# Nine split panel buffers, output panels one tile later, and a new order at the block boundaries of a transformer on one core

## The chip, the cores and the metric

The kernel runs on one core of a Trainium2 chip, as one program in one launch. The metric is the device time of that launch in microseconds. The kernel before takes 1075.33 us, the median of three runs (1075.19 to 1076.16). The engines' names in the profile: PE is TensorE, PEld its weight load, DVE VectorE, ACT ScalarE, POOL GpSimd, SP SyncE, which here only issues DMAs.

## The reference

The input is x, 256 tokens by 1024, in float32. Two layers and a second block follow each other. All weights are float32 and are read once.

```
# layer 0: mixer = gmlp, layer 1: mixer = differential attention
y = mixer(rmsnorm(h, norm_g[layer, 0]))
h = h + rmsnorm(y, norm_g[layer, 1])
y = conv_ffn(rmsnorm(h, norm_g[layer, 2]))
h = h + rmsnorm(y, norm_g[layer, 3])
# conv_ffn: causal convolution of 3 taps over tokens, then gelu
hh = causal_dwconv(x @ w_up, conv_w, conv_b)
g, u = hh[..., :2816], hh[..., 2816:]
return (gelu(g) * u) @ w_down
# second block
x = x + 0.5 * swiglu(rms_norm(x, ffn1_norm), w_gate, w_up, w_down)
u = rms_norm(x, mix_norm) @ w_in           # MLA heads and MoBA heads, 8 each
x = x + concat([mla(u), moba(u)]) @ w_out
x = x + 0.5 * swiglu(rms_norm(x, ffn2_norm), w_gate2, w_up2, w_down2)
return rms_norm(x, final_norm)
```

## The kernel before

Every product is made in three: a float32 operand is split into a high part (rounded to fp32r) and a low part (the rest), and high x high, low x high and high x low are added in PSUM. The weights come as 352 panels of 128 x 1024 in the order in which they are used. A panel n is loaded by SP into one of RAWS = 5 buffers `raw`; ACT makes its high part (`s.copy` in `upto`, L442) and DVE its low part (`upto`, L855), each into one of RING = 8 buffers `WH` and `WL`. ACT may write a high part when PE has used panel n - 8 (semaphore `used`); DVE waits for the high part (`hi`), PE for the low part (`lo`, in `ready`), or in `wide_tile` first for the high part alone. The order in which ACT and DVE do panels beside their other work is written by hand: `upto(n)` makes all panels up to n, and in an FFN `share` divides a lead of RING panels over a step.

The stages are GMLP (24 panels), FFN0 (66), DIFF (32), FFN1, FFN2 (66 each), MIX (32) and FFN3 (66), at `STARTS`; between two stages lies a boundary b = 1 to 6, and after FFN3 the final norm. Boundaries 1 to 4 have a norm of y before it is added (`POST`).

An FFN has NF = 22 hidden tiles. Tiles 0 and 1 are made with tokens in rows from four panels x (`first_four`, `values`); from tile 2 on there is a gate panel g, an up panel u (`wide_tile`) and, four tiles behind, an output panel d (`rows`), which adds to Y for both token tiles t = 0, 1. The last six output panels stand at the end (`_ffn_order`, `tail`): first all for t = 0, with the first panel's t = 1 part before the last of them, then t = 1. So the next boundary works on t = 0 while PE makes t = 1. Hidden tile f goes over DVE and ACT (`summed`, `first_taps`, `gated_up`, `hidden_high`, `hidden_low`) and is waited for as `hl`.

At a boundary, for each t: y is squared on ACT and multiplied by the gain on DVE (`y_gained`), added to h (`h_add`, or `h_plus_y` where there is no norm of y), h is squared on ACT in two halves (`h_rms`), DVE turns the first half sum into a bias (`half_mean`), ACT takes the root, DVE the reciprocal and x (`x_normed`, L894, in three parts), PE transposes (`turn_x`, L1473), ACT and DVE split x (`x_high`, `x_low`, L899). DVE makes one or two panels' low parts between (`upto(base + 2)`, `upto(base + 3)`). PE then takes the four first panels for t = 0, transposes x of t = 1, and takes them for t = 1.

In MIX, heads 8 to 11 are MoBA pairs and 12 to 15 MLA pairs. A pair goes through `scores` (PE), `combine` (DVE), `exps` (ACT), `turn` (PE, transposes into bank PB), `turned_out` (ACT), `weigh_values` (PE), `outs` (DVE), `pair_out` (PE, transposes, also into PB), `cast` (ACT) and `low_out` (DVE). From head 12 on the output projection (`rows`) lies between these steps, and the last four output panels stand in the `tail` of boundary 6. `pair_out(a)` waits for `ov_r` (from `outs`) and, for 11 and 15, for `al` (from `low_out` of the pair before).

At the start SP loads x transposed in four parts and the panels, ACT loads the gain g0 and makes x's high parts (`x0_high`, L629). At the end the two halves of each token tile are stored by SP.

Of the kernel before, what the change touches and what calls it, by code (L numbers as in the profile page):

```python
# [23 lines left out]
P = 128  # L24
# [8 lines left out]
RING = 8  # L33
# [58 lines left out]
def build_program(nc, io):  # L92
    with ExitStack() as ctx:
# [12 lines left out]
        h = sb("h", [P, TT, D])  # L106
# [8 lines left out]
        big2 = sb("big2", [P, 2048])  # L115
# [18 lines left out]
        bt, sd2, rs2 = (sb(n, [P, TT]) for n in ("bt", "sd2", "rs2"))  # L134
# [21 lines left out]
        xn = w3[:, 1:3, :].rearrange("p a b -> p (a b)")[:, 0:TT * D].rearrange("p (t d) -> p t d", t=TT)  # L156
        posf = w3[:, 0, 0:3 * (T + TT)].rearrange("p (a b) -> p a b", a=3)
# [3 lines left out]
        u8 = big2[:].rearrange("p (k t) -> p k t", k=KT)  # L161
        xT = big2[:].rearrange("p (k t) -> p k t", k=KT)
# [7 lines left out]
        otok = big2[:].rearrange("p (t e d) -> p t e d", t=TT, e=HEADS)  # L170
        mobaV = big1[:, 0:1024].rearrange("p (t c) -> p t c", t=TT)
        mlaV = big1[:, 1024:2048].rearrange("p (t c) -> p t c", t=TT)
        qT = big2[:].rearrange("p (e t) -> p e t", e=HEADS)
# [24 lines left out]
        def turned(t, i):  # L198
# [26 lines left out]
        h_sq0, h_sq1, bt_r, h_std, xn_r, xt_r, xh_r, xl_r, hg_r, out0_r, out1_r = (  # L225
            sem(n) for n in ("h_squares0", "h_squares1", "bt_r", "h_std", "xn_r", "x_turned", "xh_r", "xl_r", "h_gained",
# [9 lines left out]
        ssd_r, on_r = sem("ssd_r"), sem("on_r")  # L236
# [68 lines left out]
        def _(sp):  # L305
# [22 lines left out]
            load(0), load(1)  # L328
# [6 lines left out]
            for t in range(TT):  # L335
                sp.dma_start(h[:, t, :], io["x"][t]).then_inc(x_in[t], 16)
# [40 lines left out]
        def _(pool):  # L377
# [3 lines left out]
            g.memset(ones[:], 1.0)  # L381
            g.memset(eps[:], EPS).then_inc(consts, 1)
# [49 lines left out]
        def _(act):  # L432
# [29 lines left out]
            def h_rms(b, t):  # L462
                for c, done in ((0, h_sq0), (1, h_sq1)):
# [4 lines left out]
                    s.activation(sqj[:, t, half(c)] if b else xn[:, t, half(c)], h[:, t, half(c)], ACT.Square,  # L468
                                 accum_out=ss2[:, t, c:c + 1]).then_inc(done, 1)
                act.wait_ge(h_sq1, 2 * b + t + 1)  # L470
                act.wait_ge(bt_r, 2 * b + t + 1)
                s.activation(sd2[:, t:t + 1], ss2[:, t, 1:2], ACT.Sqrt, bias=bt[:, t:t + 1], scale=1.0 / D)\
                    .then_inc(h_std, 1)
# [5 lines left out]
            def boundary(b, func):  # L479
# [12 lines left out]
                else:  # L492
                    h_rms(b, 0)
                    upto(base + 2)
# [8 lines left out]
            def final_norm():  # L503
                for t in range(TT):
# [4 lines left out]
                        .then_inc(out0_r, 1)  # L509

# [89 lines left out]
            def exps(a):  # L600
# [4 lines left out]
                for m in range(2):  # L605
# [3 lines left out]
                                        accum_out=sm[:, b, 2 + m:3 + m])  # L609
                last.then_inc(ex_r, 1)  # L610
# [10 lines left out]

            act.dma_start(g0[:], io["gain_first"]).then_inc(g0_in, 16)
# [172 lines left out]
            def cast(a):  # L795
                act.wait_ge(ot_r, a + 1)
                s.copy(AH[:, a - 4 if a < 12 else a - 12, :], PB[:, 0:T]).then_inc(ah, 1)
# [1202 lines left out]
```

## Time and profile before

| what | value |
|---|---|
| median of 3 runs | 1075.33 us |
| the profiled execution | 1076.43 us |
| its span, first to last instruction | 1074.6 us |
| PE busy | 1054.8 us, 98% |
| DVE busy | 776.3 us, 72% |
| ACT busy | 654.5 us, 61% |
| HBM read | 195.35 MB, 183 GB/s |

A row of the timeline has the start, the length, engine, line, operation, what it writes and reads, the shapes and the count of merged instructions; in brackets stands the engine's idle time before it and what ended it. Products are pipelined: the length of one (0.39 us) is longer than the step from one start to the next, and the ends are modelled. So a stall of PE is read from starts.

### The profile page before, as it was taken

The numbers are of one execution on the slowest core, as the hardware profiler recorded it, in microseconds if no ns is written. First come the engines' busy times: TensorE is split into PE (matmuls) and PEld (weight loads), VectorE is DVE, ScalarE is ACT, GpSimd is POOL, SyncE is SP. The second block draws the span as 40 slices with busy tenths as digits, with TensorE's granted clock in tenths as the row PEclk, the third lists the DMA queues.
The fourth block names the chain that finished last, engine by engine and source line by source line (L and its number), as shares of the span: only waits on it lengthen the run. The fifth ranks groups of instructions, "written<-read, shape, count | busy, mean of one in ns | idle before, by whom it ended". The sixth has DMA issues, their size and how long they took to land.

```text
span 1074.6 us, 15598 instructions
## 1 busy us (share of the span) xinstructions
PE 1054.8 (98%) x5944; PEld 911.8 (85%) x5944; DVE 776.3 (72%) x1229; ACT 654.5 (61%) x1176; POOL 36.4 (3%) x38
## 2 busy tenths in 40 slices
PE   7999999999999999999999999999999999999997
PEld 5987888888799878888887888888899988888886
DVE  5888988878767889878887755665676857566554
ACT  6767765567657778566667645545556657454454
POOL 0830000000000000000000000000000000000000
PEclk9999999999999999999999999999999999999999
DMA  9763766565463347666554765567345525656651
GB/s 356 229 232 125 252 202 204 186 203 185 171 220 106 111 150 245 194 198 194 183 189 135 239 197 193 177 195 215 129 163 161 197 59 181 211 176 196 190 183 40
DMA packets 56779, 198.14 MB, mean 184 GB/s; under 512 B 6577, under 2 KB 8537, under 8 KB 56705
## 3 DMA queue, kind: packets, MB, share of 16 engines
q1 hardware_dynamic: 56448, 196.94, 56.2%
q8 instruction: 48, 0.79, 0.3%
q14 instruction: 27, 0.21, 0.1%
q0 software_dynamic: 112, 0.20, 0.1%
q10 hardware_dynamic: 144, 0.00, 0.0%
HBM read 195.35 MB, written 1.25 MB: 183 GB/s over the span
## 4 chain that ended last, share of the span: by engine, by line
PE 93%; DVE 4%; ACT 2%; issue 1%; DMA 0%; SPq 0%; ACTq 0%
PE G L1407 27%; PE Y L1465 25%; PE G L1411 14%; PE G L1392 3%; PE G L1393 3%; PE G L1394 3%; PE G L1442 2%; PE G L1443 2%; PE G L1448 2%; PE Y L1460 1%; DVE w_low L855 1%; PE Y L1393 1%; PE Y L1392 1%; PE Y L1394 1%; PE G L1590 1%; PE Y L1473 1%
## 5 line engine op out<-in xcount | busy, mean ns | idle before, releaser
L855 DVE TENSOR_TENSOR w_low<-raw,w_high 128x1024 fp32r<-128x1024 f32 x352 | 425.0, 1225 | 37.4 <-ACT w_high L442 35.7
L442 ACT CAST w_high<-raw 128x1024 fp32r<-128x1024 f32 x352 | 363.8, 1046 | 10.8 <-DMA raw<-in_panels 10.8
L1407 PE MATMUL G<-x_parts,w_high 128*128 128x512 f32 x1280 | 319.6, 392 | 0.0
L1407 PEld LDWEIGHTS G<-x_parts,w_high 128*128 128x128 f32 x1280 | 234.1, 188 | 44.7
L529 ACT COPY big<-G 128x512 f32<-128x512 f32 x80 | 46.8, 585 | 237.9 <-PE G L1411 237.9
L1411 PEld LDWEIGHTS G<-x_parts,w_low 128*128 128x128 f32 x1280 | 174.6, 190 | 12.5
L1411 PE MATMUL G<-x_parts,w_low 128*128 128x256 f32 x1280 | 178.5, 282 | 0.0
L959 DVE TENSOR_TENSOR w<-G,big 128x512 f32<-128x512 f32 x80 | 55.3, 691 | 164.5 <-ACT big L529 164.3
L1465 PE MATMUL Y<-w_high,a_high 128*128 128x512 f32 x420 | 132.0, 395 | 1.1 <-DVE a_low L968 1.1
L1465 PE MATMUL Y<-w_high,a_low 128*128 128x512 f32 x420 | 130.1, 391 | 0.0
L1465 PE MATMUL Y<-w_low,a_high 128*128 128x512 f32 x420 | 129.7, 390 | 0.0
L1465 PEld LDWEIGHTS Y<-w_high,a_low 128*128 128x128 f32 x420 | 78.9, 188 | 17.3
L1465 PEld LDWEIGHTS Y<-w_low,a_high 128*128 128x128 f32 x420 | 78.9, 188 | 17.1
L1465 PEld LDWEIGHTS Y<-w_high,a_high 128*128 128x128 f32 x420 | 73.2, 189 | 12.0 <-DVE a_low L968 1.9
L986 DVE SCALAR_TENSOR_TENSOR w<-w,par 128x255 f32<-128x255 f32 (+1 forms) x160 | 70.2, 480 | 1.4
L1392 PE MATMUL G<-x_parts,w_high 128*128 128x256 f32 x224 | 64.3, 287 | 0.0
L1394 PE MATMUL G<-x_parts,w_low 128*128 128x256 f32 x224 | 63.3, 283 | 0.0
L1393 PE MATMUL G<-x_parts,w_high 128*128 128x256 f32 x224 | 63.3, 283 | 0.0
L1442 PE MATMUL G<-w_high,x_parts 128*128 128x512 f32 x140 | 56.4, 403 | 3.0 <-DVE w_low L855 3.0
L1443 PE MATMUL G<-w_low,x_parts 128*128 128x512 f32 x140 | 54.7, 391 | 0.0
L1448 PE MATMUL G<-w_high,x_parts 128*128 128x512 f32 x140 | 54.6, 390 | 0.0
L557 ACT ACTIVATE w<-w,par 128x256 f32<-128x256 f32 x80 | 43.8, 596 | 7.2 <-DVE w L959 7.1
(246 smaller groups left out, 1185.1 us busy)
## 6 DMA issues: line engine op xcount, KB each, us to landing
raw<-in_panels SPq DMA_DIRECT2D x352, 512.0 KB, 4.3
gain_pre<-in_gains SPq DMA_DIRECT2D x7, 512.0 KB, 6.4
gain_post<-in_gains SPq DMA_DIRECT2D x4, 512.0 KB, 7.0
big<-in_xT SPq DMA_DIRECT2D x4, 256.0 KB, 7.3
h<-in_x SPq DMA_DIRECT2D x2, 512.0 KB, 8.4
big<-rel_rows SPq DMA_DIRECT2D x8, 128.0 KB, 5.0
out_y<-w SPq DMA_DIRECT2D x4, 256.0 KB, 2.2
big<-in_w_s SPq DMA_DIRECT2D x1, 512.0 KB, 10.0
```

The lines of the kernel that those rows point to most:

```text
L442: s.copy(WH[:, n % RING, :], raw[:, n % RAWS, :]).then_inc(hi, 1)
L855: v.tensor_tensor(WL[:, n % RING, :], raw[:, n % RAWS, :], WH[:, n % RING, :].bitcast(F32), ALU.subtract).then_inc(lo, 1)
L986: last = v.scalar_tensor_tensor(out=wb[:, f % 2, m, T - n:T], in0=gate_of(f, m)[:, 0:n], scalar=par[:, c:c + 1], in1=wb[:, f % 2, m, T - n ...
L1392: mm(out, WH[:, j, c:c + w], xh, start=first, stop=False, skip_group_check=skip)
L1393: mm(out, WH[:, j, c:c + w], xl, start=False, stop=False, skip_group_check=skip)
L1394: return mm(out, WL[:, j, c:c + w], xh, start=False, stop=last, skip_group_check=skip)
L1407: mm(out, WH[:, n % RING, k * P:(k + 1) * P], X2[:, k, :, :], start=k == 0, stop=False, skip_group_check=True)
L1411: last = mm(out[:, 0:T], WL[:, n % RING, k * P:(k + 1) * P], X2[:, k, 0, :], start=False, stop=k == KT - 1, skip_group_check=True)
L1442: mm(out, xh, hic, start=k == 0, stop=False)
L1443: mm(out, xh, loc, start=False, stop=False)
L1448: last = mm(out, xl, hic, start=False, stop=k == KT - 1)
L1465: end = mm(Y[:, 2 * t + c, :], x, w[:, j, half(c)], start=start, stop=stop)
```

## The change

- `RING` is 9. The leads in `share` stay at 8 (ACT) and 7 (DVE) panels for tiles up to 13 and are one more after it.
- Output panels stand five tiles behind, and seven of them at the end of an FFN.
- `h` gets a column more in each token tile, filled by POOL with the root of 1024 x 1e-6. `h_rms` squares 512 and 513 columns with a scale of 1024^-0.5, and the root takes the first half's sum as its bias. `half_mean` and its semaphore are gone.
- The boundaries' order on DVE: `h_add(b, 1)` before `x_low(b, 0, 2)`; without a norm of y, panel base + 3 is made after `h_plus_y(b, 1)` and base + 2 before `x_normed(b, 0)`. On ACT base + 2 before `h_rms(b, 0)` there.
- `first_four` takes its last two panels for t = 0 in a new order (`last_values`): the low part of the last panel is needed for the last two of 24 products.
- The last tile of a conv FFN: `hidden_low` of the tile before stands between the two pairs of taps.
- The start: PE makes 12 products of `ones` at once and 4 when x's first part is made; panel 0 is issued on ACT's queue, before the gain.
- MIX: `scores(9)` and `turn(8, 1)` stand between the two tiles of pair 2; `scores` of 9 and 11 use the banks of the others; `pair_out` of 8 to 10 writes Y's bank 2 and not PB. From 12 on, the first half of the softmax has a semaphore of its own, `cast` stands between the halves, `pair_out` after the second `weigh_values`, `outs` before `low_out`, and panels up to B + 35 are made inside the loop.
- The end: the first half of each token tile is stored from ACT's queue.

```diff
-RING = 8
+RING = 9
@@ _ffn_order
-        if 4 <= f < NF - 2:
-            seq.append(("d", f - 4))
-    return seq + [("d", f) for f in range(NF - 6, NF)]
+        if 5 <= f < NF - 2:
+            seq.append(("d", f - 5))
+    return seq + [("d", f) for f in range(NF - 7, NF)]
@@ buffers, score_banks
-        h = sb("h", [P, TT, D])
+        h = sb("h", [P, TT, D + 2])
...
-            return Y[:, 2:4, :] if a < 7 or a in (9, 11) else Y[:, 0:2, :]
+            return Y[:, 2:4, :] if a < 7 else Y[:, 0:2, :]
+
+        def pair_turned(a):
+
+            return (Y[:, 2, :] if a < 11 else PB)[:, 0:T]
@@ SP
             x_part(0)
-            load(0), load(1)
+            load(1)
...
-                for c in range(2):
-                    sp.wait_ge((out0_r, out1_r)[c], t + 1)
-                    sp.dma_start(io["out"][tok(t), half(c)], xn[:, t, half(c)]).then_inc(out_sem, 16)
+                sp.wait_ge(out1_r, t + 1)
+                sp.dma_start(io["out"][tok(t), half(1)], xn[:, t, half(1)]).then_inc(out_sem, 16)
@@ POOL
+            g.memset(h[:, :, D:D + 1], (EPS * D) ** 0.5)
@@ ACT h_rms
+                    cols = slice(c * 512, (c + 1) * 512 + c)
+                    s.activation((sqj if b else sqx)[:, t, cols], h[:, t, cols], ACT.Square, scale=D ** -0.5,
+                                 accum_out=ss2[:, t, c:c + 1]).then_inc(h_sq, 1)
+                act.wait_ge(h_sq, 4 * b + 2 * t + 2)
+                s.activation(sd2[:, t:t + 1], ss2[:, t, 1:2], ACT.Sqrt, bias=ss2[:, t, 0:1]).then_inc(h_std, 1)
@@ ACT boundary, without a norm of y
+                    upto(base + 2)
                     h_rms(b, 0)
-                    upto(base + 2)
@@ ACT final_norm
+                    act.wait_ge(out0_r, t + 1)
+                    act.dma_start(io["out"][tok(t), half(0)], xn[:, t, half(0)]).then_inc(out_sem, 16)
@@ ACT share (DVE: 7 and RING - 1)
-                todo = min(seen + RING, PANELS - 1) + 1 - made[0]
+                todo = min(seen + (8 if f < NF - 8 else RING), PANELS - 1) + 1 - made[0]
@@ ACT exps
+                    if m == 0:
+                        if a >= HEADS:
+                            last.then_inc(ex0_r, 1)
+                        if between is not None:
+                            between()
@@ ACT start
+            act.dma_start(raw[:, 0, :], io["panels"][0]).then_inc(ld[0], 16)
             act.dma_start(g0[:], io["gain_first"]).then_inc(g0_in, 16)
@@ ACT heads 12 to 15
                 turned_out(a, 0), turned_out(a, 1)
-                if a > 12:
-                    cast(a - 1)
-                if a < 14:
-                    upto(B + 20 + a)
-                if a < 15:
-                    exps(a + 1)
-                if a >= 14:
-                    upto(B + 34)
+                upto(B + 20 + a)
+                if a == 12:
+                    exps(13)
+                elif a < 15:
+                    exps(a + 1, lambda: cast(a - 1))
+                else:
+                    cast(14)
@@ DVE boundary, with a norm of y
                     h_add(b, 0)
-                    half_mean(b, 0)
...
                     y_gained(b, 1, 1)
+                    h_add(b, 1)
                     x_low(b, 0, 2)
-                    h_add(b, 1)
-                    half_mean(b, 1)
-                    upto(base + 3)
@@ DVE boundary, without
                     h_plus_y(b, 0)
-                    half_mean(b, 0)
+                    upto(base + 2)
                     x_normed(b, 0)
-                    upto(base + 2)
                     x_low(b, 0, 0), x_low(b, 0, 1), x_low(b, 0, 2)
-                    upto(base + 3)
                     h_plus_y(b, 1)
-                    half_mean(b, 1)
+                upto(base + 3)
                 x_normed(b, 1)
@@ DVE conv_ffn
+                    if f == NF - 1:
+                        first_taps(f, lambda: hidden_low(ph, NF - 2))
+                        continue
@@ DVE heads 12 to 15
+                upto(B + 20 + a)
+                outs(a)
                 if a > 12:
                     low_out(a - 1)
-                if a < 14:
-                    upto(B + 20 + a)
-                outs(a)
@@ PE
+            def last_values(b, n, out, t):
+
+
+                part = sixth(b, t, 2)
+                ready(n)
+                pe.wait_ge(xh_r, part)
+
+                def both(level, W_part, q, last=False):
+                    for k2 in range(2):
+                        k = 2 * q + k2
+                        end = mm(out, X2[:, k, level, tok(t)], W_part[:, (n + q - 2) % RING, half(k2)],
+                                 start=False, stop=last and k2 == 1)
+                    return end
+
+                both(0, WH, 2), both(0, WL, 2)
+                pe.wait_ge(hi, n + 2)
+                both(0, WH, 3)
+                pe.wait_ge(xl_r, part)
+                both(1, WH, 2), both(1, WH, 3)
+                ready(n + 1)
+                return both(0, WL, 3, True)
...
-                for p in range(4):
-                    last = values(b, n + p, p, out[0], 0)
+                for p in range(2):
+                    values(b, n + p, p, out[0], 0)
+                last = last_values(b, n + 2, out[0], 0)
...
+            def run_up(n):
+
+                for _ in range(n):
+                    mm(Y[:, 0, 0:P], ones[:], ones[:], start=True, stop=True)
+
+            run_up(12)
+            pe.wait_ge(x0h, 1)
+            run_up(4)
             value_panels(0, 0, (0, 1))
...
-                if a in (11, 15):
+                if a <= 11 or a == 15:
                     pe.wait_ge(al, HEADS + a)
...
-            turn(8, 0), scores(9), turn(8, 1), weigh_values(8, 0), moba_pair(2), weigh_values(8, 1)
+            turn(8, 0)
+            moba_pair(2, lambda: (scores(9), turn(8, 1), weigh_values(8, 0)))
+            weigh_values(8, 1)
...
                 weigh_values(a, 0)
+                out_split(a - 11)
+                rows(B + 24 + a - 11, (a - 7) % KT, 0, False, False)
+                weigh_values(a, 1)
                 if a > 12:
                     pair_out(a - 1)
-                if a < 14:
-                    out_rows(a - 11)
-                weigh_values(a, 1)
-            out_rows(3)
+                rows(B + 24 + a - 11, (a - 7) % KT, 1, False, False)
```

## Rows read from the trace of the kernel before

**Rows 1.** The page: busy time of PE; the granted clock in 40 slices.

```profile
PE 1054.8 (98%) x5944; PEld 911.8 (85%) x5944; DVE 776.3 (72%) x1229; ACT 654.5 (61%) x1176; POOL 36.4 (3%) x38
...
PEclk9999999999999999999999999999999999999999
```

**Rows 2.** The waits of PE: who waited for whom, us in total, times, longest.

```profile
PE G L1422 <- ACT w_high L442: 7.2, 1, 7.2
PE G L1442 <- DVE w_low L855: 3.0, 3, 1.4
PE Y L1473 <- DVE w L894: 1.2, 4, 0.4
PE Y L1465 <- DVE a_low L968: 1.1, 2, 0.5
```

**Rows 3.** Stretch table, 98 to 255: length, busy PE, PEld, DVE, ACT, POOL, clock, DMA.

```profile
98.00:255.00 157.00, 157.00 (x844) 135.92 (x843) 130.99 (x203) 101.78 (x163) 2.41 (x2) 1.00 0.67 211
```

**Rows 4.** Timeline of the start, all engines.

```profile
0.74 0.40 ACTq L622 DMA_DIRECT2D g<-in_gain_first  x1
...
4.97 0.91 ACT L629 ACTIVATE x_parts<-big,g 128x256 fp32r<-128x256 f32 x2 [2.30 <-DMA g<-in_gain_first]
...
7.19 3.75 PE L1422 MATMUL G<-w_high,x_parts 128*128 128x512 f32 x8 [7.19 <-ACT w_high L442]
...
13.15 0.39 PE L1448 MATMUL G<-w_high,x_parts 128*128 128x512 f32 x1
...
13.38 0.40 PE L1442 MATMUL G<-w_high,x_parts 128*128 128x512 f32 x1
```

**Rows 5.** DMA issues of the first 45 us: count, size, median us to landing.

```profile
raw<-in_panels SPq DMA_DIRECT2D x19, 512.0 KB, 6.7
...
g<-in_gain_first ACTq DMA_DIRECT2D x1, 4.0 KB, 4.2
```

**Rows 6.** Timeline of boundary 3: DVE from 386.49, then PE from 388.41.

```profile
386.49 0.69 DVE L899 TENSOR_TENSOR x_parts<-G,x_parts 128x512 fp32r<-128x512 f32 x1 [0.30 <-ACT x_parts L477]
...
387.29 1.42 DVE L874 SCALAR_TENSOR_TENSOR h<-w,rs,h 128x512 f32<-128x512 f32 x2
...
388.90 1.22 DVE L855 TENSOR_TENSOR w_low<-raw,w_high 128x1024 fp32r<-128x1024 f32 x1
...
390.22 1.54 DVE L894 SCALAR_TENSOR_TENSOR w<-h,rs,gain_pre 128x256 f32<-128x256 f32 x3
...
388.41 0.39 PE L1448 MATMUL G<-w_high,x_parts 128*128 128x512 f32 x1
390.17 0.50 PE L1442 MATMUL G<-w_high,x_parts 128*128 128x512 f32 x1 [1.37 <-DVE w_low L855]
...
391.66 1.04 PE L1473 MATMUL Y<-cst,w 128*128 128x128 f32 x8
392.60 0.47 PE L1442 MATMUL G<-w_high,x_parts 128*128 128x512 f32 x1
```

**Rows 7.** Timeline of PE at the tail of FFN0.

```profile
260.07 0.73 PE L1465 MATMUL Y<-w_high,a_high 128*128 128x512 f32 x2 [0.54 <-DVE a_low L968]
```

**Rows 8.** Timeline of PE: second token tile of boundary 1, first of boundary 6.

```profile
90.68 0.83 PE L1473 MATMUL Y<-cst,w 128*128 128x128 f32 x4 [0.42 <-DVE w L894]
...
881.42 0.83 PE L1473 MATMUL Y<-cst,w 128*128 128x128 f32 x4 [0.35 <-DVE w L894]
```

**Rows 9.** Timeline of PE in MIX: scores(9), then weigh_values(10, 0) and pair_out(9).

```profile
804.80 0.50 PE L1575 MATMUL Y<-qk 64*128 64x128 f32 x4 [0.41 <-ACT qk L620]
...
824.26 0.39 PE L1604 MATMUL G<-big,w 128*128 128x64 f32 x2
824.69 0.41 PE L1814 MATMUL G<-cst,otk 128*128 128x128 f32 x2
```

**Rows 10.** Timeline of DVE and ACT at the last pair: outs(15), turned_out(15, 1).

```profile
872.73 0.85 DVE L1312 TENSOR_SCALAR otk<-G,rs 128x64 f32<-128x64 f32 x4
...
870.91 0.48 ACT L614 COPY w<-G 128x384 f32<-128x384 f32 x1 [1.24 <-PE G L1590]
```

**Rows 11.** The chain that ended last, one of its 17 pieces from 1066 on.

```profile
1070.06 0.08 DVE bt L885
```

More of the change, by code:

```diff
@@ L133, in build_program @@
         bt1, sd1, rs1 = (sb(n, [P, TT]) for n in ("bt1", "sd1", "rs1"))
-        bt, sd2, rs2 = (sb(n, [P, TT]) for n in ("bt", "sd2", "rs2"))
+        sd2, rs2 = (sb(n, [P, TT]) for n in ("sd2", "rs2"))
         g0 = sb("g0", [P, KT])
@@ L224, in build_program @@
             sem(n) for n in ("y_done", "y_squares", "y_gained", "yb_r", "y_std", "h_r"))
-        h_sq0, h_sq1, bt_r, h_std, xn_r, xt_r, xh_r, xl_r, hg_r, out0_r, out1_r = (
-            sem(n) for n in ("h_squares0", "h_squares1", "bt_r", "h_std", "xn_r", "x_turned", "xh_r", "xl_r", "h_gained",
+        h_sq, h_std, xn_r, xt_r, xh_r, xl_r, hg_r, out0_r, out1_r = (
+            sem(n) for n in ("h_squares", "h_std", "xn_r", "x_turned", "xh_r", "xl_r", "h_gained",
                           "out0_r", "out1_r"))
@@ L462, in h_rms @@
             def h_rms(b, t):
-                for c, done in ((0, h_sq0), (1, h_sq1)):
+                for c in range(2):
                     if b:
@@ L598, in swiglu_ffn, with exps @@
                     share(f, base, 1)
-            def exps(a):
+            def exps(a, between=None):
                 b = a % 2
@@ L881, in h_plus_y @@
                                            in1=h[:, t, half(c)], op0=ALU.mult, op1=ALU.add).then_inc(h_r, 1)
-            def half_mean(b, t):
-                dve.wait_ge(h_sq0, 2 * b + t + 1)
-                v.tensor_scalar(bt[:, t:t + 1], ss2[:, t, 0:1], 1.0 / D, EPS, ALU.mult, ALU.add).then_inc(bt_r, 1)
             def x_normed(b, t):
@@ L939, in final_norm @@
                     v.tensor_tensor(xn[:, t, half(0)], h[:, t, half(0)], gN[:, half(0)], ALU.mult).then_inc(hg_r, 1)
-                    half_mean(7, t)
                     dve.wait_ge(h_std, 14 + t + 1)
@@ L951, in share @@
                 seen = base + (FFN_AT["u", f] if f >= 2 else 2 + f)
-                todo = min(seen + RING - 1, PANELS - 1) + 1 - made[0]
+                todo = min(seen + (7 if f < NF - 8 else RING - 1), PANELS - 1) + 1 - made[0]
                 upto(made[0] - 1 + -(-todo // left))
@@ L979, in conv_ffn, with first_taps @@
             def conv_ffn(ph, base):
-                def first_taps(f):
+                def first_taps(f, between=None):
                     dve.wait_ge(tap2, ph * NF + f + 1)
@@ L990, in first_taps @@
                             link(last)
+                            if between is not None:
+                                between()
                     last.then_inc(taps, 1)
@@ L1081, in _ @@
             v.tensor_copy(relt, Y[0:HEADS, 3, 0:REL]).then_inc(relt_r, 1)
-            upto(7)
-            half_mean(0, 0)
             upto(8)
-            half_mean(0, 1)
             dve.wait_ge(h_std, 2)
@@ L1375, in _ @@
             upto(B + 34)
-            upto(B + 35)
             boundary(6)
@@ L1546, in ffn @@
                 turn_first(0)
-                for i, (kind, f) in enumerate(FFN_ORDER[4:-6]):
+                for i, (kind, f) in enumerate(FFN_ORDER[4:-7]):
                     n = base + 4 + i
@@ L1558, in ffn @@
                         wide_tile(n, gate_up(f)[:, 0 if kind == "g" else 1, :])
-                last = range(NF - 6, NF)
+                last = range(NF - 7, NF)
                 tail(b + 1, [f % KT for f in last], b < 6,
@@ L1566, in scores @@
                     pe.wait_ge(qk_r, a + 1)
-                if 0 < a < 7:
+                if 0 < a < 7 or 8 < a < 13:
                     pe.wait_ge(nm_r, a)
@@ L1581, in turn @@
                     pe.wait_ge(at_r, a + 1)
+                elif m == 0:
+                    pe.wait_ge(ex0_r, a - HEADS + 1)
                 else:
@@ L1585, in turn @@
                     pe.wait_ge(pt_r, seen_turns(a, m))
-                if a >= 10 and m == 0:
+                if a >= 12 and m == 0:
                     pe.wait_ge(al, HEADS + (12 if a == 12 else a - 1))
@@ L1746, in column_factors, with moba_pair @@
                 last.then_inc(cbc, 1)
-            def moba_pair(j):
+            def moba_pair(j, between=None):
                 if j < 2:
@@ L1754, in moba_pair @@
                     tile_out(B + 10 + 2 * j + m, G[:, (j + 1) % 2, m * T:(m + 1) * T])
-                    if j == 1 and m == 0:
-                        column_factors()
+                    if m == 0 and between is not None:
+                        between()
             def mla_q(u):
@@ L1813, in pair_out @@
                 for t in range(TT):
-                    last = nc.tensor.transpose(PB[:, t * P:(t + 1) * P], otk[:, a % 2, t, :], ident)
+                    last = nc.tensor.transpose(pair_turned(a)[:, t * P:(t + 1) * P], otk[:, a % 2, t, :], ident)
                 last.then_inc(ot_r, 1)
```

32 lines of the change are left out of this document (12 added, 20 removed).

## Prediction, made before the changed kernel ran

> **What bounds the kernel now.** I read the page first: PE is busy 98% of the span and the slices show less only in the first and the last [rows 1]. So the product stream sets the time, and a change that takes no product away can only win what PE loses between products. The view of waits sums that up [rows 2]: 7.2 us before the first product, 3.0 us for the low half of a panel (three times, 1.4 the longest; the other two 0.85 at 277.14 and 0.80 at 577.71), 1.2 us for the normalised x, 1.1 us for a hidden tile's low half (twice). These are idle times; the modelled end of a product covers part of every stall, so I take stalls from starts. Two neighbours of 512 columns start 0.227 us apart (13.15 to 13.38, [rows 4]), so 388.41 to 390.17 is a loss of 1.53 us where the idle column says 1.37 [rows 6]. Inside an FFN there is nothing to win: in 98 to 255 us PE has no idle time, with DVE busy 131.0 of 157.0 [rows 3]. Then the first 14 us [rows 4, 5], one boundary in full [rows 6], and single stalls elsewhere [rows 7 to 10].
>
> **The start.** PE begins at 7.19. [...] The loss is 5.96 - 14 x 0.227 = 2.8 us. The change puts 12 dummy products in front of the first x, and 4 after it. [...]
>
> Against it: panel 0 now goes by ACT's queue, and the 4 KB of g0 behind it. Before, g0 was issued at 0.74 and released x_high at 4.97; then x_high and w_high lead to the first product 2.2 us later [rows 4]. g0 takes 4.2 us to land alone on its queue, a panel 6.7 [rows 5]. Bounds for the new landing: 0.4 us later (only ACT's second issue) to 2.3 later (behind a whole panel). I take +1.4, since the panel ahead of it shares the DMA engines with x and panel 1. The first product then comes at 8.6 and the start wins 2.8 - 1.4 = 1.4, rounded down to 1.3 for a dummy that is still running (0.4 to 2.3). PE's later arrivals find the panels ready: low halves of 1, 2 and 3 end at about 11, 12.9 and 15 for products at 11.3, 14 and 16.8; the rest of stage GMLP has no PE stall over 0.4 us and its DVE chain starts from PE's own results.
>
> [...]
>
> **FFN tails.** PE waits 0.54 us idle (0.70 by starts) at 260.07 for the low half of hidden tile 20 [rows 7], and as much at 560.55 (the second of the 1.1 in [rows 2]); the swiglu FFNs have none. With seven output panels at the end, one more part of six products (6 x 0.227 = 1.36 us) lies between the last up tile and this wait. 1.36 > 0.70: both go, with the slower restart behind them (0.1). Worth 2 x 0.8 = 1.6. In exchange the opening steps without an output panel are one more; DVE was ahead there and PE never waited, so 0, and at worst one w_low, 1.22 us, in each of the two.
>
> **Boundaries.** DVE's chain sets them. At boundary 3 after the last y_gained it idles 0.30, does x_low 0.69, h_add 1.42, half_mean 0.15, w_low of panel 3 1.22 (its end, 390.11, frees PE), then three x_normed 1.54 [rows 6]. New order: h_add first, x_low, w_low, x_normed. h_add starts 0.9 earlier (x_low and its wait are out), half_mean is gone; w_low ends at 389.65. PE reaches the low products of panel 3 last: 12 products of panels 0 and 1 end at 387.3, 10 more run to 389.55, so 0.15 is left of 1.53. But what is late next is x_normed: reciprocal at 389.7, the third part ready at 391.4, and PE can't start the second token tile before 391.9 against 392.5. So 0.6, not 1.4; the removed half_mean gives another 0.2 at the first token tile. Boundary 3: 0.8. The same working elsewhere:
> - boundary 1: stalls 0.58, 0.12, 0.39 and three of 0.06 by starts at 90.68 to 91.9 [rows 8]; chain 0.96 earlier, 0.3 left; with half_mean 1.1.
> - boundary 2: plain value panels, no late order. w_low 0.5 earlier of the 1.0 lost: 0.5.
> - boundary 4: as 3 with 0.96 lost; x_normed left 0.4 late: 0.7.
> - boundary 5 (no post norm): w_low no longer lies before h_plus_y, stalls of 0.9 at 764.8 to 765.9 vanish: 0.8.
> Sum 3.9 (2.5 to 4.7). The h squares with the extra column (513 for 512) cost nothing visible.
>
> **Mixing stage.** scores(9) waited for qk at 804.80, 0.57 by starts; now a whole tile lies before it, at two more switches of form of 0.08: +0.4. pair_out of 8, 9, 10 wrote the bank that ACT still copied: the last L1604 start to L1814 is 0.32 us where 0.11 is the step [rows 9], 3 x 0.2 = 0.6. Heads 12 to 14 win 0.4 the same way. Then a loss: w_low of panel B+35 is moved to before outs(15) on DVE, and its w_high behind turned_out(15) on ACT (870.91 + 0.48, then about 1.04). DVE waits for it, then 1.22, then outs(15) 0.85, which stood at 872.73 [rows 10], then low_out(14) 0.42, which pair_out(15) also needs: 874.4 against 873.5. PE stands 0.9. The wait at 881.42 for x_normed (0.51 by starts and 0.23 between the parts, [rows 8]) goes, as far as the 0.9 has not eaten it. Heads 12 to 15 with boundary 6: 0.0 (-0.4 to +1.1). Stage: 1.0.
>
> **The end.** half_mean stands in the chain that ended last with 0.08 and the hand-over behind it [rows 11]: 0.1. Two queues issue the last halves at once, 0.4 earlier for the second, but 512 KB take their time either way: 0.1 to 0.4, together 0.2.
>
> Dummy products on PE are 16, all before the first real one, and free as long as that one waits for g0. ACT's issue of the first output half at 1064 stands before nothing urgent; nine buffers only loosen waits (w_high waits for the panel nine back instead of eight).
>
> **Sum.** 1.3 + 1.6 + 3.9 + 1.0 + 0.2 = 8.0 us. The profiled execution took 1076.43 with a span of 1074.6, so it lies 1.1 over the median 1075.33. The sum is on its span: 1066.6; the median follows as 1075.33 - 8.0 = 1067.3. About 0.2% (2.15 us) is what a measurement can tell from no change.
>
> **Rivals.**
> 1. All late work is hidden: g0 lands early (+1.0) and DVE's w_low does not delay outs(15) (+1.1). Then 1065.2. For it: both bounds are real; against it, program order. 0.2.
> 2. The dummies don't lift the clock or g0 is latest: start 0 or a loss of 0.5. By bounds 8.0 - 1.3 - 0.5 = 6.2: 1069.1. [...] 0.17.
> 3. The freed chains meet each other: a stall moved by reordering returns in another boundary (as w_low to x_normed above) and only half of boundaries and mixing is kept, 1.3 + 1.6 + 2.4 + 0.2 = 5.5, less w_low in two FFN openings 2.4: 3.1, 1072.2. 0.12.
> 4. The changed queues do nothing in sum: within 2.15 us. 0.04.
> 5. Slower: after the dummies PE stands idle for g0 and the clock is taken back, and rises late. Each full product at the lower level costs 0.2, and the 2.8 of the start is not won. 8.0 - 2.8 = 5.2 is gone after 26 slow products beyond those of before, and from 37 on it is slower by over 0.2%: the whole of the first value stage (96 products) would give 1075.33 - 5.2 + 83 x 0.2 = 1086.7. Against it: PE stood 1.4 us at boundary 3 and its next products kept the pace. 0.03.
> The forecast itself, 7 to 9 us: 0.44.
>
> **Range.** 1064.3 (rival 1 with the end at its best) to 1070.8 (rival 2 with boundaries at their low bound). It leaves out rival 4, 5 and most of 3. Faster 0.93, same 0.04, slower 0.03.
>
> **What would show it.** First real product at 8.6 and 0.23 apart from the start; no L1465 wait for a_low at the two conv tails; no wait of L1442 for w_low of over 0.6; at boundary 3 a wait of L1473 for x_normed in its place; a wait of pair_out(15) near 874 for DVE. Wrong would be: products at 0.43 steps after 8.6, or w_low waits inside an FFN.

## The result, and where the time went

The changed kernel takes 1078.01 us (median of 18 runs, 1076.79 to 1079.32) against 1075.34 before: a ratio of 1.002 (95% interval 1.0013 to 1.0026), 2.7 us slower. The forecast was 1067.3, in a range from 1064.3 to 1070.8. The profiled execution has a span of 1075.1 us, against 1074.6.

The stalls did what the prediction said of them. The waits of PE in the changed kernel (waited for, us in total, times, longest), against [rows 2]:

```profile
PE Y L1639 <- ACT x_parts L643: 1.6, 1, 1.6
PE Y L1639 <- POOL eps L388: 1.1, 1, 1.1
PE G L1848 <- DVE a_low L1322: 0.8, 1, 0.8
PE Y L1495 <- DVE w L903: 0.4, 2, 0.2
PE Y L1598 <- ACT qk L633: 0.3, 1, 0.3
PE G L1422 <- ACT w_high L448: 0.2, 1, 0.2
PE G L1495 <- DVE w L903: 0.2, 1, 0.2
```

The 3.0 us for w_low are gone, the 1.1 for a_low are gone, the 1.2 for the normalised x is 0.4. What is left in the list are the dummies (L1639) at the start, the 0.8 of pair_out(15) that was forecast as 0.9, and small change. By this list the kernel had to be faster. It is not, so time was lost where nothing waits. The stretch from 98 to 255 us, inside an FFN, shows it without any wait; the same columns as [rows 3]:

```profile
98.00:255.00 157.00, 157.00 (x836) 133.72 (x835) 131.05 (x204) 101.35 (x164) 1.56 (x2) 1.00 0.68 211
```

PE is busy all of the 157 us, as before, at the same granted clock, but has 836 products in it, before 844 (the x in brackets): on average a product takes 1% longer. The groups of PE by line say which (busy us, mean ns):

```profile
L1407 PE MATMUL G<-x_parts,w_high 128*128 128x512 f32 x1280 | 325.3, 396 | 0.0
L1411 PE MATMUL G<-x_parts,w_low 128*128 128x256 f32 x1280 | 175.8, 280 | 0.0
L1487 PE MATMUL Y<-w_high,a_high 128*128 128x512 f32 x420 | 134.0, 400 | 0.0
```

and before:

```profile
L1407 PE MATMUL G<-x_parts,w_high 128*128 128x512 f32 x1280 | 319.6, 392 | 0.0
L1411 PE MATMUL G<-x_parts,w_low 128*128 128x256 f32 x1280 | 178.5, 282 | 0.0
L1465 PE MATMUL Y<-w_high,a_high 128*128 128x512 f32 x420 | 132.0, 395 | 1.1 <-DVE a_low L968 1.1
```

Products of 512 columns became slower and those of 256 a little faster. Neighbours of the pipeline overlap (0.39 us long, 0.23 from start to start), so I took from the packed trace the mean distance from a product's start to the next start, over all pairs that nothing holds up (under 250 ns for 512 columns, under 150 for 256): 228.6 ns became 233.2, and 118.2 became 115.9. These two numbers are called the pace below. With 3072 and 2378 such products that is 3072 x 4.66 - 2378 x 2.38 = 14.3 - 5.7 = 8.7 us lost. That is more than the change won.

### The profile page after: what moved, and what is told of

Its sections match the earlier page's. It is cut to its first block, busy times and chain, and to the rows that moved or that the text cites. A ratio compares the mean times of both kernels' runs of the same rounds, so it can differ in the third digit from the quotient of the medians.

```text
span 1075.1 us, 15630 instructions
## 1 busy us (share of the span) xinstructions
PE 1064.2 (99%) x5976; PEld 910.3 (85%) x5976; DVE 774.0 (72%) x1213; ACT 653.2 (61%) x1176; POOL 36.3 (3%) x39
## 4 chain that ended last, share of the span: by engine, by line
PE 95%; ACT 2%; DVE 2%; DMA 1%; issue 0%; ACTq 0%
PE G L1407 28%; PE Y L1487 27%; PE G L1411 14%; PE G L1392 3%; PE G L1394 3%; PE G L1393 3%; PE G L1442 2%; PE G L1448 2%; PE G L1443 2%; PE Y L1482 2%; PE Y L1392 1%; PE Y L1393 1%; PE Y L1394 1%; PE G L1461 1%; PE G L1615 1%; PE Y L1495 1%
## 5 line engine op out<-in xcount | busy, mean ns | idle before, releaser
L1407 PE MATMUL G<-x_parts,w_high 128*128 128x512 f32 x1280 | 325.3, 396 | 0.0
L1411 PE MATMUL G<-x_parts,w_low 128*128 128x256 f32 x1280 | 175.8, 280 | 0.0
L1487 PE MATMUL Y<-w_high,a_low 128*128 128x512 f32 x420 | 132.3, 396 | 0.0
L1487 PE MATMUL Y<-w_low,a_high 128*128 128x512 f32 x420 | 132.1, 395 | 0.0
L1394 PE MATMUL G<-x_parts,w_low 128*128 128x256 f32 x224 | 62.6, 279 | 0.0
L1442 PE MATMUL G<-w_high,x_parts 128*128 128x512 f32 x120 | 48.7, 406 | 0.1
L1443 PE MATMUL G<-w_low,x_parts 128*128 128x512 f32 x120 | 47.5, 395 | 0.0
L1448 PE MATMUL G<-w_high,x_parts 128*128 128x512 f32 x120 | 47.5, 395 | 0.0
```

Source lines behind the costliest of these rows:

```text
L1394: return mm(out, WL[:, j, c:c + w], xh, start=False, stop=last, skip_group_check=skip)
L1407: mm(out, WH[:, n % RING, k * P:(k + 1) * P], X2[:, k, :, :], start=k == 0, stop=False, skip_group_check=True)
L1411: last = mm(out[:, 0:T], WL[:, n % RING, k * P:(k + 1) * P], X2[:, k, 0, :], start=False, stop=k == KT - 1, skip_group_check=True)
L1442: mm(out, xh, hic, start=k == 0, stop=False)
L1443: mm(out, xh, loc, start=False, stop=False)
L1448: last = mm(out, xl, hic, start=False, stop=k == KT - 1)
```

## What sets the pace of a product: where its operands lie

The change alters the shape and the operands of no product in an FFN, only the order of some. It does give h two columns more per row, which moves what is allocated behind it. In the build of before, every large buffer starts 128 bytes past a multiple of 512 (x_parts at byte 110720 of a partition). In that of the changed kernel raw, w_high and w_low still do; h takes 16 bytes more, and x_parts, a_high and a_low start 32 bytes further within 512 (x_parts at 118944). Theory A was that this shift sets the pace; its rivals were B, the dummy products, and C, the ninth buffer. The first two runs move buffers. The first pads the changed kernel to a multiple of 64:

```diff
-        h = sb("h", [P, TT, D + 2])
+        h = sb("h", [P, TT, D + 16])
...
-        big2 = sb("big2", [P, 2052])
+        big2 = sb("big2", [P, 2064])
```

> The changed kernel with the rows of h padded to D+16 columns instead of D+2 and big2 to 2064 instead of 2052, so that x_parts and all behind it stand at multiples of 64 bytes again; nothing else. In the trace of the changed kernel a product of 512 columns follows its neighbour after 233.2 ns on average (before: 228.6) and one of 256 after 115.9 (118.2); 3072 and 2378 of them make 14.3 - 5.7 = +8.7 us. Theory A, the 16 bytes by which x_parts was moved set the pace: pace back at 228.6 and 118.2, time 1078.0 - 8.7 = 1069.3. Theory B, the dummy products at the start set the rhythm of all later ones: no change, 1078.0. Theory C, the ninth buffer or the traffic it brings: no change, 1078.0.

Measured: 1080.04 us, 2.0 slower still; pace 232.4 and 118.0 ns. Theory A had the pace back at 228.6, so a start at a multiple of 64 is not what counts; but the pace did react to the padding. The second does nothing to the kernel before but move the same buffers:

```diff
+        pad = sb("pad", [P, 4])
         h = sb("h", [P, TT, D])
```

> The kernel before with 16 unused bytes per partition between w_low and h, nothing else. Theory A: the 512-column pace becomes 233.2 ns, time 1075.3 + 8.7 = 1084.0. Theories B and C: 1075.3.

Measured: 1083.04 us (ratio 1.007, 1.0057 to 1.0082), pace 233.3 and 115.9 ns. Sixteen bytes that nothing reads, with which x_parts starts 32 bytes further (110752), cost 7.7 us, and give the pace of the changed kernel, though this kernel has eight buffers and no dummies: theories B and C fall. The groups of this run:

```profile
L1408 PE MATMUL G<-x_parts,w_high 128*128 128x512 f32 x1280 | 325.3, 396 | 0.0
L1412 PE MATMUL G<-x_parts,w_low 128*128 128x256 f32 x1280 | 176.0, 280 | 0.0
```

The run without the dummies (its other part is read below):

```diff
-            run_up(12)
-            pe.wait_ge(x0h, 1)
-            run_up(4)
```

> The changed kernel without its 16 dummy products. The first real product comes at about 9.5 us as in the changed kernel and the first ones run 0.43 us apart again, which costs up to 2.8 less the 0.4 that the changed kernel still lost there. Theories A and C: pace 233.2, time 1078.0 + 2.4 = 1080.4. Theory B: pace 228.6, time 1080.4 - 8.7 = 1071.7.

Measured: 1078.85 us, pace 233.3: the dummies are not the cause. (The time was some 1.5 under the forecast.) So it is a place, yet not one that 64-byte alignment mends. The new theory R: what counts is the distance of the buffers to each other. Its rival M: the absolute place, or a unit of over 512 bytes. In the padded run x_parts lay 128 bytes off the panels' place within 512. Four runs are on it. The first is the changed kernel with its distance restored:

```diff
         h = sb("h", [P, TT, D + 2])
+        pad = sb("pad", [P, 120])
         X2 = sb("x_parts", [P, KT, 2, T], F32R)
```

> The changed kernel with 480 unused bytes per partition between h and x_parts. In the build of before every large buffer starts at 128 bytes past a multiple of 512; in the changed kernel raw and the w panels still do and x_parts, a_high and a_low stand 32 bytes further (in the run with 64-byte alignment 128 bytes further, in the shifted kernel before 32 again). Here all of them are at 128 past a multiple of 512 once more. Theory R, what counts is that the two operands of a product start at the same place within 512 bytes: the pace is back at 228.6 and 118.2 ns, 1078.0 - 8.7 = 1069.3. Rival M, what counts is a larger unit than 512 or an absolute place: pace 232 to 233, 1078 to 1080.

Measured: 1069.39 us (1068.14 to 1070.1), ratio to before 0.994 (0.9928 to 0.9953); pace 228.5 and 118.3. A line of padding is worth 8.6 us. It was forecast at 1069.3. The chain that ended last shows the same 42 products in the changed kernel and in this one (start, length, us):

```profile
1049.58 9.80 PE Y L1487 x42
```

```profile
1041.24 9.55 PE Y L1488 x42
```

9.80 / 42 is 233 ns, 9.55 / 42 is 227.

The next puts 32 bytes ahead of gain_post in the kernel before, so that only other engines' tiles and constants move:

```diff
+        pad = sb("pad", [P, 8])
         gP = sb("gain_post", [P, D])
```

> The kernel before with 32 unused bytes ahead of gain_post: the w panels, x_parts, a_high and a_low stay where they were; gains, work tiles and the constants behind them move by 32 bytes. If the operands of the large products alone matter: 1075.3, pace 228.6. If it is the other engines' tiles: up to 1083, pace 233.

Measured: 1075.73 us, pace 228.5, no difference (0.9993 to 1.0011). Then the 32 bytes stand ahead of raw, so that everything moves together:

```diff
+        pad = sb("pad", [P, 8])
         raw = sb("raw", [P, RAWS, W])
```

> The kernel before with 32 unused bytes ahead of raw, so that all buffers move together and keep their places to each other. Theory R: nothing changes, 1075.3, pace 228.6. Rival M (absolute place): as the shifted kernel before, 1083, pace 233.

Measured: 1075.59 us, pace 228.5 (0.9992 to 1.001). A shift of 32 bytes of all buffers costs nothing, and one of x_parts and what follows it costs 7.7 us: the distance between the buffers matters, not the absolute place. Is it a clash of PE's reads with the accesses of another engine or of the transfers? The stretch tables of the chain's last products say no, first in the changed kernel, then in the repadded one (columns as in [rows 3]):

```profile
1055.00:1059.30 4.30, 4.30 (x20) 3.47 (x19) 0.00 (x0) 0.00 (x0) 0.00 (x0) 1.00 0.02 4
```

```profile
1047.00:1050.70 3.70, 3.70 (x18) 3.08 (x17) 0.00 (x0) 0.00 (x0) 0.00 (x0) 1.00 0.02 4
```

VectorE, ScalarE and GpSimd do nothing there and the DMA share is 0.02, yet the products start 233.3 ns apart in the one and 226.7 in the other. So neither makes the difference. That it lies within PE's own reads is my estimate, by exclusion: no trace shows a read.

Then other distances between the panels and x_parts, a_high, a_low, all as in the run with pad = 4 floats but with 64, 32 and 16 floats:

> The kernel before with 256 unused bytes between w_low and h: x_parts, a_high and a_low now stand 256 bytes off the panels' place within 512. Theory R says another pace than 227 ns, 1080 to 1084, if the unit is 512 or more; 1075.3 if it is 256 or less.

> The kernel before with 128 unused bytes between w_low and h. A shift by 256 left the pace at 228.5, one by 32 made it 233.3, and in the changed kernel one by 128 went with 232.4 and 118.0 (1080.0 against 1069.4 without it). Theory R with a unit of 256: pace 232.4, time 1075.3 + 10.6 = 1086. If the unit is 128: 1075.3, and the 64-byte-aligned run was slow by something else.

> The kernel before with 64 unused bytes between w_low and h. By 32 the time went to 1083.0, by 128 to 1084.5, by 256 it stayed at 1075.2. If a distance that is no multiple of 256 costs, whatever it is: 1082 to 1086, pace 232 to 234. If only some distances collide: 1075.3 and 228.5.

```
distance within 512   run                        time     512 cols  256 cols
  0 bytes             before                     1075.3   228.6     118.2
  32                  before, 4 floats           1083.0   233.3     115.9
  64                  before, 16 floats          1077.5   231.7     115.1
  128                 before, 32 floats          1084.5   232.4     117.7
  256                 before, 64 floats          1075.2   228.5     118.3
```

A distance of 256 is free, so of the distances tried the multiples of 256 keep the pace, and every other one costs; but not evenly. 64 costs 1.8 us only (ratio 1.0015, 1.0006 to 1.0024): by the pace the products of 512 columns lose 3072 x 3.1 = 9.5 there and those of 256 win 2378 x 3.1 = 7.4. My 1082 to 1086 for it was wrong.

If it is two reads of PE, which two? R1 says: the columns and the weights of one product. R2 says: the columns of one product and the weights of the next. In the trace of before these two do overlap: at 103.00 us the last product with w_high of a wide tile starts, at 103.01 the first weight load of w_low, and at 103.23 its product. In this run w_low alone is off by 32:

```diff
+        pad = sb("pad", [P, 8])
         WL = sb("w_low", [P, RING, W], F32R)
+        pad2 = sb("pad2", [P, 120])
         h = sb("h", [P, TT, D])
```

> The kernel before with w_low alone moved by 32 bytes within 512; w_high, x_parts, a_high and a_low keep their places. Theory R1, it is a matter of each product's own two operands: products with w_low run at 233 (512 columns) and 117 ns (256), those with w_high stay at 227 and 120; in an FFN tile of 8 + 8 products only the 8 of 256 columns change. Theory R2, it is the weights loaded for the next product against the columns of the present one: the last product before a change to w_low is slow, and so are all in the values, where w_high and w_low alternate. Time between 1072 (256-column products alone 2 to 3 ns faster) and 1083.

Measured: 1079.98 us, 4.2 more than before, pace 231.1 and 117.2: the place of w_low alone makes over half of the loss of the run with 32 bytes. The output rows of this run, whose columns come from w and whose weights from a_high or a_low:

```profile
L1467 PE MATMUL Y<-w_high,a_high 128*128 128x512 f32 x420 | 132.8, 397 | 0.9 <-DVE a_low L970 0.9
L1467 PE MATMUL Y<-w_low,a_high 128*128 128x512 f32 x420 | 132.0, 396 | 0.0
L1467 PE MATMUL Y<-w_high,a_low 128*128 128x512 f32 x420 | 130.0, 391 | 0.0
```

From start to start the one with w_low went from 227.8 to 233.4 ns, the one between w_high and a_low stayed (228.5; 228.7). That fits R1 and R2 alike. But w_high with a_high, whose places did not change, went from 229.7 to 231.4, and that fits neither.

The two forms differ at the joints of a wide tile of an FFN: eight products of 512 columns with weights from w_high, then eight of 256 with weights from w_low, all with columns from x_parts. The last of the 512 has its own operands in place and the first weights of w_low behind it; over the 160 tiles it went from 226.7 to 233.4 ns. That is as R2 says. The last of the 256 has its own weights from w_low, and behind it weights that are in place; it went from 120.0 to 114.8, which only R1 has. And the sixth product of the tile, with everything in place, went from 227.0 to 231.3. So neither form holds alone. Shown is that the places of PE's operand buffers to each other set the pace; whether reads meet, which, and where, stays open.

The operand buffers of all these builds start at multiples of 32 bytes; their place alone cost up to 2% of a product (228.6 to 233.3 ns).

## The start

```profile
0.74 0.41 ACTq L635 DMA_DIRECT2D raw<-in_panels  x1
...
1.18 0.45 ACTq L636 DMA_DIRECT2D g<-in_gain_first  x1
...
7.61 0.91 ACT L643 ACTIVATE x_parts<-big,g 128x256 fp32r<-128x256 f32 x2 [4.45 <-DMA g<-in_gain_first]
8.17 1.16 PE L1639 MATMUL Y<-ones 128*128 128x128 f32 x8 [1.62 <-ACT x_parts L643]
...
9.50 2.12 PE L1422 MATMUL G<-w_high,x_parts 128*128 128x512 f32 x8 [0.17 <-ACT w_high L448]
```

This is the changed kernel's timeline. The landing of g0 releases the high part of x at 7.61; in [rows 4] it was 4.97. Forecast was 1.4 later, 2.3 at most; it is 2.6. The DMA issues of its first 12 us have both transfers of ACT's queue (KB each, us to landing):

```profile
raw<-in_panels ACTq DMA_DIRECT2D x1, 512.0 KB, 5.3
...
g<-in_gain_first ACTq DMA_DIRECT2D x1, 4.0 KB, 6.4
```

Panel 0 is there at 0.74 + 5.3 = 6.0 and g0 at 1.18 + 6.4 = 7.6: the 4 KB land 1.6 us behind all of the 512. Two more profiles with this order of issues have the same, 5.0 and 6.1 us to landing in the repadded kernel, 5.2 and 6.3 with the start alone; the late end of my bounds was the one to take. The products then run at the full pace, 0.23 us from start to start, from the second one, and the 15th starts at 12.87 against 13.15: 0.3 won, of 1.3. The next run has the start alone, on the kernel before:

```diff
-            load(0), load(1)
+            load(1)
...
+            act.dma_start(raw[:, 0, :], io["panels"][0]).then_inc(ld[0], 16)
             act.dma_start(g0[:], io["gain_first"]).then_inc(g0_in, 16)
...
+            run_up(12)
+            pe.wait_ge(x0h, 1)
+            run_up(4)
             value_panels(0, 0, (0, 1))
```

> The kernel before with the new start alone: 16 dummy products, and panel 0 by ACT's queue ahead of g0. The trace of the changed kernel has the 15th real product at 12.87 us against 13.15 before, so this is worth 0.3: theories A and C 1075.0 with the pace at 228.6; theory B 1075.0 + 8.7 = 1083.7 with the pace at 233.2. The prediction on record had 1.3 for this part: 1074.0.

Measured: 1076.83 us (1075.64 to 1078.03), ratio 1.0012 (1.0003 to 1.0021): a loss of 1.5, where the forecasts were a gain of 0.3 and of 1.3. The pace is 228.5. Its stretch table shows why (length, PE, PEld, DVE, ACT, POOL, granted clock, DMA):

```profile
5.00:7.00 2.00, 0.45 (x5) 0.26 (x3) 0.00 (x0) 0.00 (x0) 0.00 (x0) 1.00 1.04 400
7.00:8.00 1.00, 0.00 (x0) 0.00 (x0) 0.01 (x1) 0.55 (x2) 0.00 (x0) 0.79 1.07 432
8.00:11.00 3.00, 2.99 (x11) 2.80 (x12) 2.55 (x4) 3.00 (x6) 0.00 (x0) 0.50 1.04 408
```

The dummies end at 5.5, PE stands for 2.6 us until x is there, and the granted clock goes down to 0.50 from 8 to 11 us. A record of the dummies starts there 0.21 us after its neighbour, ahead of the pause 0.11. That is rival 5 in small. The profile of the run padded to a multiple of 64 has it too: a pause of 1.9 us behind the dummies, then 0.52 from 8.6 to 12 us, with products of 512 columns 0.43 us apart. It seems to happen in some executions only: the changed kernel's 18 runs fall in two groups, 1076.79 to 1077.15 with a mean clock of 0.998 to 0.999, and 1077.85 to 1079.32 with 0.996 or 0.997. The one profile is of the first group, with a clock of 1.00 throughout the start, behind a pause of 1.6 us.

Next, the repadded kernel with panel 0 back on SP's queue:

```diff
-            load(1)
+            load(0), load(1)
...
-            act.dma_start(raw[:, 0, :], io["panels"][0]).then_inc(ld[0], 16)
```

> The repadded kernel with panel 0 back on SP's queue, so that g0 is alone on ACT's; the 16 dummy products stay. In the repadded kernel x_high waited for g0 until 7.3 us and the first real product came at 9.2; in the start run the granted clock fell to 0.5 from about 7.8 to 11 us, after PE had stood for 2.6 us between the dummies and x. Theory, g0 behind panel 0 is what spoils the start: g0 releases x_high at 5.0 as before, the dummies reach to 6.5, the first real product comes at 7.2 to 7.4 at the full pace, 1.9 less than 1069.4 and the lowered clock of some runs (up to 1.1) gone: 1066.3 to 1067.5, and the runs closer together. Rival, the start is set by the transfers of x and panel 1 whatever the queue: 1069.4, or PE waits for them later.

Measured: 1067.54 us, and the runs lie within 0.3 (1067.38 to 1067.68) where they lay within 2.0. First real product at 6.80, full pace from the second on. But of the 2.4 us by which it comes earlier, 0.9 are left in the profiled span (1065.3 against 1066.2). The dummies alone on the kernel before, panel 0 as it was, say where the rest goes:

> The kernel before with the 16 dummy products alone, panel 0 left on SP's queue. Theory, the dummies win the slow products of the start and the moved panel was what lost them again: first real product at 7.0 at the full pace, 14 x 0.2 = 2.8 less, 1072.5 to 1073. Rival, warm products only reach the next late panel sooner: 1074.5 to 1075.3 (the run with panel 0 back has new waits of 0.8 us in sum for w_low there).

Measured: 1075.03 us against 1075.66, 0.6 between medians where 2.8 was the theory; the ratio (0.9996, 0.9987 to 1.0005) does not tell it from nothing. The rival holds. From its timeline:

```profile
7.01 2.12 PE L1422 MATMUL G<-w_high,x_parts 128*128 128x512 f32 x8 [0.47 <-ACT w_high L442]
...
21.41 1.05 ACT L442 CAST w_high<-raw 128x1024 fp32r<-128x1024 f32 x1 [3.61 <-DMA raw<-in_panels]
...
23.77 0.50 PE L1442 MATMUL G<-w_high,x_parts 128*128 128x512 f32 x1 [0.53 <-DVE w_low L855]
...
59.95 0.70 PE L1465 MATMUL Y<-w_high,a_high 128*128 128x512 f32 x2 [0.33 <-issue]
```

The 15th product starts at 10.34, 2.8 earlier than in the profile of before, but a panel lands at 21.4 in both kernels (before: w_high at 21.44 after 3.61 us of waiting, too), and at 23.77 PE waits for it. Product by product against the profile of before, the lead of 2.8 is 2.0 behind this wait. It is 1.5 behind a second one at 59.95; the profile names no releaser there, but ScalarE's a_high ends at 59.96. To the end it is 1.6 (spans of 1073.0 and 1074.6). The first 30 us are the transfers' as much as PE's: the DMA share is 1.04 from 10 to 20 us and 1.03 from 20 to 30.

The rest of the missing gain was never there. The 2.8 was read from one execution, in which 13 steps were slow (0.43 us, after them 0.23). The profiles of the other kernels whose start is that of before show 13, 8, 10, 7, 10, 6 and 9 slow steps (all shifted, vectors shifted, 256, 32, 64 and 128 bytes, w_low shifted): the rise comes at another moment each time, and the 15th product at 11.9 to 12.9. The profiled execution of before, 1.1 us above its median, had it latest; 1.6 less 1.1 is 0.5, about what the medians show. Without the dummies the changed kernel takes 1078.85 against 1078.01, 0.8 more, with intervals of the ratio to before that overlap (1.0019 to 1.0044; 1.0013 to 1.0026).

## The mixing stage, and a version that beats both

In the repadded kernel pair_out(15) waits exactly as in the changed one:

```profile
863.80 1.23 DVE L869 TENSOR_TENSOR w_low<-raw,w_high 128x1024 fp32r<-128x1024 f32 x1 [3.43 <-ACT w_high L449]
864.95 0.85 DVE L1315 TENSOR_SCALAR otk<-G,rs 128x64 f32<-128x64 f32 x4
865.72 0.41 DVE L1323 TENSOR_TENSOR a_low<-G,a_high 128x256 fp32r<-128x256 f32 x1
...
866.28 0.41 PE L1849 MATMUL G<-cst,otk 128*128 128x128 f32 x2 [0.83 <-DVE a_low L1323]
```

DVE idles 3.43 us for the w_high of a panel that is not needed yet, with outs(15) behind it. The run takes that panel behind the head's work, on DVE and on ACT:

```diff
-                upto(B + 20 + a)
+                if a < 15:
+                    upto(B + 20 + a)
                 outs(a)
...
+            upto(B + 35)
             low_out(15)
```

The last two lines put it between low_out(14) and low_out(15) on DVE; on ACT its w_high goes between cast(14) and cast(15).

> As the run with panel 0 back, and in the mixing stage w_low of panel B+35 behind outs(15) and low_out(14) on DVE, its w_high behind cast(14) on ACT. The repadded kernel has a wait of 1.0 us by starts of pair_out(15) for a_low at 866.3. Theory: that wait goes and nothing comes in its place, 1.0 less than the run with panel 0 back: 1065.3 to 1066.5. Rival: the panel is then late for its own rows or for boundary 6, and the 1.0 comes back there: no difference.

Measured: 1066.58 us, 1.0 less than the run before it, and 9.2 less than before (ratio 0.9915, 0.9901 to 0.9928). It is faster than both kernels. The wait of pair_out(15) is gone and no new one came; the largest that is left, 0.7, is the panel near 23.8 us:

```profile
PE Y L1642 <- POOL eps L389: 1.1, 1, 1.1
PE G L1445 <- DVE w_low L870: 0.9, 2, 0.7
PE Y L1498 <- DVE w L905: 0.4, 2, 0.2
PE Y L1601 <- ACT qk L634: 0.3, 1, 0.3
```

## Why the prediction was wrong, point by point

With the pace restored the change can be held against the sum, stage by stage; a stage reaches from the first transpose of one boundary to that of the next. The third column is the profiled execution of before less that of the repadded kernel.

```
stage                          forecast   measured
start and first value stage    1.3        0.66
boundary 1, FFN 0              1.9        1.81
boundary 2, difference stage   0.5        0.75
boundary 3, FFN 1              1.6        2.05
boundary 4, FFN 2              0.7        1.10
boundary 5, mixing stage       1.8        1.67
boundary 6, FFN 3              0.0        0.26
end                            0.2        0.11
sum                            8.0        8.41
```

The step that failed is none of the terms of the sum. It is the sentence "Inside an FFN there is nothing to win", and the silence behind it: I took for granted that there was nothing to lose, costed the wider h by its 513th column ("nothing visible"), and never asked what its new width does to the buffers behind it. That was 8.6 us (1078.01 against 1069.39 with the distance restored), more than the whole sum. Of the 10.7 us between forecast and result, 2.1 are left for the terms.

Of the terms:
- **Start.** Mis-sized: 1.3 forecast, a loss of 1.5 measured with the start alone. The 1.3 is 2.8 less 1.4, and no run shows the 2.8 as a gain. Nor is the time fixed after which the pace rises: it was 5.7 us from PE's first product in the profile of before, 3.5 with the dummies alone and 3.1 with the start alone, where the clock was down again behind the pause. What the runs show in its place is 0.6 between medians for the dummies alone. The granted clock of before does not tell why its first steps are slow: the stretch table has 1.00 from 7.19 to 12.88 us, with starts 0.43 us apart. g0 came 2.6 later, over my upper bound of 2.3; the 2.8 us of slow products were one execution's; and I read the panels up to 16.8 us, while the waits that take back what PE wins stand at 23.8 and 59.9.
- **FFN tails.** Right: no wait for a_low at the two conv tails. The longer opening cost nothing.
- **Boundaries.** Right in kind, and 1 us too careful (boundaries 1 to 4 with the two conv tails: 4.7 forecast, 5.7 measured). At boundary 3 of the changed kernel DVE does h_add, x_low, w_low, x_normed in the new order, and the reciprocal stands at 388.85 where I had it at 389.7 (0.3 of it because this boundary begins 0.3 earlier):

```profile
385.79 1.42 DVE L887 SCALAR_TENSOR_TENSOR h<-w,rs,h 128x512 f32<-128x512 f32 x2
...
387.12 0.68 DVE L908 TENSOR_TENSOR x_parts<-G,x_parts 128x512 fp32r<-128x512 f32 x1
...
387.72 1.22 DVE L868 TENSOR_TENSOR w_low<-raw,w_high 128x1024 fp32r<-128x1024 f32 x1
...
388.85 0.16 DVE L898 RECIPROCAL rs<-sd 128x1 f32<-128x1 f32 x1
```

What is late next is x_normed, as forecast: in the list above L1495 waits three times, 0.2 each.
- **Mixing stage.** Right in sum. The stall of pair_out(15) came at 872.70 with 0.99 by starts, for 0.9 forecast.
- **Rivals.** Rival 5's lowered clock came in the profiles of the start alone (0.50 from 8 to 11 us) and of the run padded to a multiple of 64 (0.52 from 8.6 to 12), at a tenth of its price. Its 0.2 for each full product is what the second shows, 0.43 against 0.23 us a step. None of the five was the one that decided, and the 0.03 for slower was for another mechanism than the one that came.
- **From the sum to the time.** The 8.4 that seems to confirm the sum is in part luck of two executions; between medians it is 5.9: the one of before is 1.1 above its median, that of the repadded kernel 1.1 below, and the time around the span is 2.1 for 1.8. Why the last is longer stays open. The stages behind the start have 7.75 of the 8.41; with panel 0 back on SP's queue the medians differ by 8.2, without it by 5.9, so the start is worth about 0.5 there and about -1.8 here, by this estimate, in line with its runs alone (0.6 and -1.5).

## What to carry to other kernels

After any change to a buffer's size, compare the start-to-start distance of the commonest product before looking at a single wait, and the starts of the operand buffers in the build; here 480 bytes of padding were worth more than all reordering. A gain at the start has to be followed to the next panel that lands at its own time. A cost read from one execution of a pace that rises at a varying moment (after 6 to 13 slow steps here) is a draw, so hold it against several profiles.

## What was not expected of the hardware

- The pace of PE's products depends on where the buffers of its two operands lie to each other: 228.6 ns on average for 512 columns at a distance of 0 bytes and 228.5 at 256, 231.7 at 64, 232.4 at 128, 233.3 at 32. Products of 256 columns do not go the same way: 118.2 at 0, 115.9 at 32, 115.1 at 64, 117.7 at 128.
- The granted clock went to 0.50 for some 3 us after a pause of PE of 2.6 us behind the dummies in one profile, and of 1.9 us in another, and stayed at 1.00 after one of 1.6 us in the profile of the changed kernel. With the start of before, the rise from 0.43 to 0.23 us a step came after 6 to 13 slow steps.
- 4 KB queued behind 512 KB on the same queue took 6.4 us to land in the changed kernel, alone 4.2 in the kernel before.
